# Seven products of quarters in place of eight in the input projection of the fourth gated network

**Profile.** How to read it: one execution, slowest core, us unless ns; L and a number is a source line. 1 busy time by engine, 2 the same in 40 slices (tenths; PEclk the granted TensorE clock), 3 DMA queues, 4 the chain that set the end, 5 groups by cost and what they waited for, 6 DMA issues and landing times. The chain is left out here.

```text
span 2809.4 us, 34056 instructions
## 1 busy us (share of the span) xinstructions
PE 2789.1 (99%) x13588; PEld 2317.0 (82%) x13588; DVE 1480.1 (53%) x2015; ACT 1002.6 (36%) x1159; POOL 39.3 (1%) x77
## 2 busy tenths in 40 slices
PE   9999999999999999999999999999999999999998
PEld 7888887788888888888877888888898988888888
DVE  7774356557753477533665444435555543633333
ACT  4222237432222322223555322324543432422222
POOL 0000000000000000000000000000000000000000
PEclk9999999999999999999999999999999999999999
DMA  5442232134432244223211322224321122222222
GB/s 177 153 137 98 98 131 65 45 120 142 149 105 105 105 145 147 104 105 108 59 48 60 120 90 105 90 105 150 112 79 66 46 81 99 91 90 93 101 103 77
DMA packets 69040, 288.27 MB, mean 103 GB/s; under 512 B 7680, under 2 KB 30336, under 8 KB 40528
## 3 DMA queue, kind: packets, MB, share of 16 engines
q1 hardware_dynamic: 60480, 257.18, 26.4%
q0 software_dynamic: 8032, 29.37, 3.2%
q10 hardware_dynamic: 432, 0.36, 0.0%
HBM read 284.78 MB, written 2.10 MB: 102 GB/s over the span
## 5 line engine op out<-in xcount | busy, mean ns | idle before, releaser
L1259 DVE TENSOR_TENSOR sb_WL<-sb_RAW,sb_WH 128x2048 fp32r<-128x2048 f32 x239 | 547.5, 2291 | 741.7 <-ACT sb_WH L522 741.7
L2211 PE MATMUL PS<-sb_HH,sb_WH 128*128 128x512 f32 (+1 forms) x2296 | 898.5, 391 | 4.6 <-DVE sb_HL L1278 1.8
L2213 PE MATMUL PS<-sb_HH,sb_WL 128*128 128x512 f32 (+1 forms) x2296 | 890.8, 388 | 0.0
L2212 PE MATMUL PS<-sb_HL,sb_WH 128*128 128x512 f32 (+1 forms) x2296 | 890.8, 388 | 0.0
L522 ACT ACTIVATE sb_WH<-sb_RAW 128x2048 fp32r<-128x2048 f32 x238 | 455.4, 1914 | 787.6 <-PE PS L2213 781.6
L2211 PEld LDWEIGHTS PS<-sb_HH,sb_WH 128*128 128x128 f32 x2296 | 431.4, 188 | 98.4 <-issue 5.8
L2212 PEld LDWEIGHTS PS<-sb_HL,sb_WH 128*128 128x128 f32 x2296 | 431.6, 188 | 89.7 <-issue 2.4
L2213 PEld LDWEIGHTS PS<-sb_HH,sb_WL 128*128 128x128 f32 x2296 | 431.5, 188 | 88.9
L2211 PE MATMUL PS<-ff_GH,sb_WH 128*128 128x512 f32 (+1 forms) x924 | 350.6, 379 | 0.0
L2212 PE MATMUL PS<-ff_GL,sb_WH 128*128 128x512 f32 (+1 forms) x924 | 350.2, 379 | 0.0
L2213 PE MATMUL PS<-ff_GH,sb_WL 128*128 128x512 f32 (+1 forms) x924 | 350.2, 379 | 0.0
(11 more groups left out here) (404 smaller groups left out, 2517.9 us busy)
## 6 DMA issues: line engine op xcount, KB each, us to landing
sb_RAW<-in_weights SPq DMA_DIRECT2D x221, 1024.0 KB, 4.8
ff_ADAW<-in_w_ada POOLq DMA_DIRECT2D x48, 512.0 KB, 4.0
sb_RAW<-in_weights SPq DMA_DIRECT2D x39, 512.0 KB, 5.2
out_t<-sb_XT SPq DMA_DIRECT2D x8, 256.0 KB, 2.4
sb_XT<-in_x SPq DMA_DIRECT2D x3, 512.0 KB, 8.8
sb_RAW<-in_weights SPq DMA_DIRECT2D x4, 256.0 KB, 4.0
b_CT<-in_ctx POOLq DMA_DIRECT2D x1, 1024.0 KB, 5.3
hy_BD<-in_c_gates POOLq DMA_DIRECT2D x1, 512.0 KB, 3.4
```

The costliest lines, as they stand in the source:

```text
L1259: dve.tensor_tensor(WL[slot][:, :], RAW[slot][:, :], f32(WH[slot][:, :]), ALU.subtract).then_inc(*T["w_lo"].up())
L2211: pe.matmul(out, wh, xh, start=start, stop=False)
L2212: pe.matmul(out, wh, xl, start=False, stop=False)
L2213: return pe.matmul(out, wl, xh, start=False, stop=stop)
```

**Timings so far.**

- median of 3 runs: 2810.04 us (2809.08 to 2812.15)
- the profiled execution's own time: 2811.03 us
- its span: 2809.4 us
- PE (TensorE matmul) busy: 2789.1 us, 99%
- PEld (weight load) busy: 2317.0 us, 82%
- DVE (VectorE) busy: 1480.1 us, 53%
- ACT (ScalarE) busy: 1002.6 us, 36%
- POOL (GpSimd) busy: 39.3 us, 1%
- mean granted TensorE clock: 0.998

**Computes.**

```python
def _swiglu(h, w_in, w_out):
    a, b = jnp.split(h @ w_in, 2, axis=-1)
    return (jax.nn.silu(a) * b) @ w_out
...
        x = x + 0.5 * _swiglu(_rmsnorm(x, ffn_norm[layer, 1]), ffn_w_in[layer, 1], ffn_w_out[layer, 1])
```

**Modification.** In the fourth network the 16 units of pairs 2 to 9 are cut in quarters: two halves `m` of the 256 features, two halves `e` of the 1024 rows; the activations in two halves `e` of rows and two halves `a` of the 512 tokens. The 2x2 product of quarters is made of seven products (the Winograd form of Strassen's scheme) in place of eight. A product is now 4 row blocks x 3 matmuls with 256 tokens each, 84 matmuls a unit; before, a unit was 48 matmuls with 512 tokens. For that:

- GpSimd makes four sums of weight quarters per unit (128 x 512 floats each), in place in `RAW`, each from the one before; it also makes the four sums of activation quarters once, and multiplies the SiLU by the inverse RMS (128 x 1024) once a pair.
- ScalarE rounds the four sums too (and copies the first product out of PSUM), VectorE takes the low parts of the three weight quarters that are used as they are and of the four sums, and joins the seven products from PSUM (four or five additions a unit).
- The products of a unit lie in four half-filled or filled banks; a pair uses all eight. `SH`/`SL` (the first three sums' parts) have one buffer.
- The gated result is kept in float32 (`GF`); its high and low parts are made behind the pairs, from pair 10 on.
- Semaphores that were used once are put together in two (`dve_once`, `act_once`), in the same order, elsewhere in the kernel.

```diff
+SEVEN = (3,)
+SEVEN_PAIRS, SEVEN_UNITS = range(2, 10), 16
...
+        WK = layout("wk", [("WK", [P, 8, SC], F32)])["WK"]
+        SIL7 = WK[:, 4:8, :].rearrange("p (m a) c -> p m (a c)", m=2)
...
+        GF = layout("gf", [("GF", [P, FT, S], F32)])["GF"]
+        glh = layout("glh", [("GLO", [P, FT, S], F32R), ("GHI", [P, FT, S], F32R)])
+        sv = layout("sv", [("HOLE", [P, 6, S], F32), ("TF", [P, 4, 4, SC], F32), ("HG", [P, KT, S], F32), ("TH", [P, 4, 4, SC], F32R),
+                           ("TL", [P, 4, 4, SC], F32R), ("SH", [P, 3, 4, P], F32R), ("SL", [P, 3, 4, P], F32R)])
+        GLO, GHI, TF, HG, TH, TL = glh["GLO"], glh["GHI"], sv["TF"], sv["HG"], sv["TH"], sv["TL"]
...
+        def sum_raw(u, q):
+
+            return quarter(RAW, u, *((1, 1), (1, 0), (0, 0), (0, 1))[q])
...
+            def seven_sums(n):
+
+                def silu_over_rms(i):
+                    pool.wait_ge(T["silu_ready"].sem, 22 * n + 2 * i + 2)
+                    pool.tensor_tensor(SIL7, SIL7, over(SIL7, RINV[:, :]), ALU.mult).then_inc(*T["q_silu"].up())
+
+                pool.wait_ge(T["q_hi"].sem, 69 * nth(n) + 1)
+                for t, (a, b) in enumerate(((tokens_of(HG, 0, 1), tokens_of(HG, 0, 0)), (tokens_of(HG, 1, 1), TF[:, 0, :, :]),
+                                            (tokens_of(HG, 1, 1), tokens_of(HG, 0, 1)), (tokens_of(HG, 1, 0), TF[:, 1, :, :]))):
+                    if t in (1, 3):
+                        pool.wait_ge(T["q_sum"].sem, 68 * nth(n) + t)
+                    pool.tensor_tensor(TF[:, t, :, :], a, b, ALU.subtract).then_inc(*T["q_sum"].up())
+                for k in range(SEVEN_UNITS):
+                    u = U_FFN[n] + 4 + k
+                    a11, a12, a21, a22 = (quarter(RAW, u, m, e) for m in range(2) for e in range(2))
+                    pool.wait_ge(T["q_raw"].sem, 32 * nth(n) + 2 * k + 1)
+                    pool.tensor_tensor(a22, a21, a22, ALU.add).then_inc(*T["q_sum"].up())
+                    pool.wait_ge(*q_sums(n, k, 0))
+                    pool.tensor_tensor(a21, a11, a21, ALU.subtract).then_inc(*T["q_sum"].up())
+                    pool.wait_ge(T["q_raw"].sem, 32 * nth(n) + 2 * k + 2)
+                    pool.wait_ge(*q_sums(n, k, 1))
+                    pool.tensor_tensor(a11, a22, a11, ALU.subtract).then_inc(*T["q_sum"].up())
+                    pool.wait_ge(*q_sums(n, k, 2))
+                    pool.tensor_tensor(a12, a12, a11, ALU.subtract).then_inc(*T["q_sum"].up())
+                    if k >= 2 and k % 2 == 0:
+                        silu_over_rms(k // 2 + 1)
+                silu_over_rms(SEVEN_PAIRS[-1])
...
+                def sums_high(k, q):
+
+                    act.wait_ge(*q_sums(n, k, q))
+                    if k and q < 3:
+                        act.wait_ge(*q_prods(n, k - 1, q + 1))
+                    act.activation(sum_high(u0 + 4 + k, q), sum_raw(u0 + 4 + k, q), ACT.Copy).then_inc(*T["q_hi"].up())
+
+                def first_product(i, s):
+
+                    act.wait_ge(*q_prods(n, 2 * (i - 2) + s, 0))
+                    if s or i > 2:
+                        act.wait_ge(*(q_posts(n, i, 1) if s else q_posts(n, i - 1, 6)))
+                    act.activation(WK[:, 0, :], PS[:, 2 * s + 1, 0:SC], ACT.Copy).then_inc(*T["q_copy"].up())
...
+                for t in range(KT):
+                    last = act.activation(HG[:, t, :], XT[:, t, :], ACT.Copy, scale=gain_of(name, t))
+                last.then_inc(*T["q_hi"].up())
+                split(u0 + 2)
+                silu(0)
+                split(u0 + 3)
+                for t in range(4):
+                    act.wait_ge(T["q_sum"].sem, 68 * nth(n) + t + 1)
+                    act.activation(TH[:, t, :, :], TF[:, t, :, :], ACT.Copy).then_inc(*T["q_hi"].up())
+                split(u0 + 4)
+                silu(1)
+                for q in range(4):
+                    sums_high(0, q)
+                for i in SEVEN_PAIRS:
+                    k = 2 * (i - 2)
+                    split(u0 + 2 * i + 1)
+                    first_product(i, 0)
+                    for q in range(4):
+                        sums_high(k + 1, q)
+                    split(u0 + 2 * i + 2)
+                    first_product(i, 1)
+                    if i < SEVEN_PAIRS[-1]:
+                        sums_high(k + 2, 0)
+                    silu(i)
+                    if i < SEVEN_PAIRS[-1]:
+                        for q in range(1, 4):
+                            sums_high(k + 2, q)
...
+                def raw_low(k):
+
+                    u = u0 + 4 + k
+                    dve.wait_ge(T["w_hi"].sem, u + 1)
+                    dve.tensor_tensor(quarter(WL, u, 1, 1), quarter(RAW, u, 1, 1), f32(quarter(WH, u, 1, 1)), ALU.subtract).then_inc(*T["q_raw"].up())
+                    lo, raw, hi = (w[u % 2][:, :].rearrange("p (k c) -> p k c", c=UC)[:, :, 0:P] for w in (WL, RAW, WH))
+                    dve.tensor_tensor(lo, raw, f32(hi), ALU.subtract).then_inc(*T["q_raw"].up())
+
+                def sums_low(k, q):
+
+                    u = u0 + 4 + k
+                    dve.wait_ge(*q_highs(n, k, q))
+                    dve.tensor_tensor(sum_low(u, q), sum_raw(u, q), f32(sum_high(u, q)), ALU.subtract).then_inc(*T["q_lo" if q < 3 else "w_lo"].up())
+
+                def joined(i, s):
+
+                    b = 2 * s
+                    near = PS[:, b, :].rearrange("p (h c) -> p h c", h=2)
+                    far = PS[:, b + 4:b + 6, :].rearrange("p b (h c) -> p (b h) c", h=2)
+                    c = [GF[:, 2 * i + m, SC * a:SC * a + SC] for m in range(2) for a in range(2)] if s else [WK[:, 4 + j, :] for j in range(4)]
+                    lower = GF[:, 2 * i + 1, :].rearrange("p (h c) -> p h c", h=2) if s else WK[:, 6:8, :]
+                    at, post = 4 * s, T["q_post"]
+                    dve.wait_ge(T["q_copy"].sem, 16 * nth(n) + 2 * (i - 2) + s + 1)
+                    dve.wait_ge(T["visit_done"].sem, u0 + 2 * i + s + 1)
+                    if s:
+                        dve.wait_ge(*q_posts(n, i, 4))
+                    else:
+                        dve.wait_ge(T["g_mul"].sem, 22 * n + 2 * i)
+                        if i > 2:
+                            dve.wait_ge(*q_posts(n, i - 1, 9))
+                    if s:
+                        dve.tensor_tensor(WK[:, 1, :], near[:, 0, :], WK[:, 0, :], ALU.add).then_inc(*post.up())
+                        dve.tensor_tensor(c[0], near[:, 1, :], WK[:, 0, :], ALU.add).then_inc(*post.up())
+                        at += 1
+                    else:
+                        dve.tensor_tensor(WK[:, 1:5:3, :], near, over(near, WK[:, 0, :]), ALU.add).then_inc(*post.up())
+                    dve.wait_ge(*q_posts(n, i, at + 1))
+                    dve.tensor_tensor(WK[:, 2:4, :], far[:, 1:3, :], over(far[:, 1:3, :], WK[:, 1, :]), ALU.add).then_inc(*post.up())
+                    dve.wait_ge(*q_posts(n, i, at + 2))
+                    dve.tensor_tensor(lower, far[:, 0:2, :], over(far[:, 0:2, :], WK[:, 3, :]), ALU.add).then_inc(*post.up())
+                    dve.tensor_tensor(c[1], far[:, 3, :], WK[:, 2, :], ALU.add).then_inc(*post.up())
+
+                def scaled_seven(i):
+
+                    dve.wait_ge(*q_posts(n, i, 4))
+                    dve.tensor_tensor(SIL7, SIL7, over(SIL7, RINV[:, :]), ALU.mult).then_inc(T["a_ready"].sem, 2)
+
+                def gated_seven(i):
+
+                    dve.wait_ge(*q_posts(n, i, 9))
+                    dve.wait_ge(T["q_silu"].sem, 8 * nth(n) + i - 1)
+                    g = GF[:, 2 * i:2 * i + 2, :]
+                    dve.tensor_tensor(g, g, SIL7, ALU.mult).then_inc(T["g_mul"].sem, 2)
...
+                raw_low(0)
+                scaled(1)
+                for q in range(4):
+                    sums_low(0, q)
+                for i in SEVEN_PAIRS:
+                    k = 2 * (i - 2)
+                    if i > 2:
+                        joined(i - 1, 1)
+                    else:
+                        gated(1)
+                    raw_low(k + 1)
+                    if i > 2:
+                        gated_seven(i - 1)
+                    for q in range(4):
+                        sums_low(k + 1, q)
+                    joined(i, 0)
+                    if i < SEVEN_PAIRS[-1]:
+                        raw_low(k + 2)
+                        scaled_seven(i)
+                        for q in range(4):
+                            sums_low(k + 2, q)
+                    else:
+                        scaled_seven(i)
+                        split(u0 + 20)
+                joined(9, 1)
+                split(u0 + 21)
+                gated_seven(9)
+                low_g(0, 3)
+                scaled(10)
...
+                def product(out, wh, wl, xh, xl):
+
+                    for k in range(4):
+                        last = three(out, wh[:, k, :], wl[:, k, :], xh[:, k, :], xl[:, k, :], k == 0, k == 3)
+                    return last
...
```

(161 more changed lines are left out.)

78 lines of the change are left out of this document (41 added, 37 removed).

**Forecast.** TensorE bounded the kernel before; afterwards the chain of 11.0 us a unit exceeds TensorE's 10.1. The stage takes 179 us against 185, less about 1.5 us at the start: some 4 us saved, 2806 us, range 2795 to 2823.

**After the run.** Slower: a run takes 1.1% more time than it did.

The changed kernel takes 2841.09 us (median of 5 runs, 2839.52 to 2841.18) against 2810.04 us of the kernel before in the same comparison: a ratio of 1.0107, with a 95% interval from 1.0096 to 1.0118, so 31 us slower. The profiled execution's span is 2839.4 us.

What follows compares the result with a forecast made beforehand.

Steps and rivals of the forecast that it cites:

- TensorE's own gain: In the seven-product units, TensorE needs 10.1 us a unit instead of 10.9; never kept waiting, 16 units give 12.8 us back.
- A gap of 1.5 us at the start: At the start of the pairs, eight gain copies ahead of unit 2's high part (5 us) cost about 1.5 us.
- one chain over VectorE, GpSimd and ScalarE: Per unit, joining (2.5 us), 0.6 us parts, four sums (5.4 us) and semaphores follow one another: 10.2 us.
- the interference: GpSimd and VectorE disturb each other under the sums of each unit: 0.5 to 1 us added, 11.0 us a unit.
- a VectorE operation that took 0.48 us alone and 0.80 beside GpSimd: Earlier profile rows cited as evidence that both engines disturb each other, ahead of adding 0.5 to 1 us a unit.
- The way to the other side: GpSimd and VectorE practically exclude each other at the memory: chain 11.9 us a unit, kernel 2818 us; slower by over 0.2%: 0.31.
- the gain comes mostly from the first two units: First two units, prepared ahead while pair 1 is multiplied, bring most of the gain: stage 179 us against 185.

**Why the prediction was wrong.**

The kernel became slower because GpSimd's new operations and those of VectorE that have both operands in the SBUF run one after the other and not beside each other. So VectorE was full: it showed as busy for 144 of 150 us, and TensorE waited for it. With GpSimd about as long at work but only writing zeros, VectorE was busy for 115 of these 150 us and the kernel took 2797.8 us; with the sums replaced by subtractions of their size in a buffer that nothing else used, it took 2841.0; and the change as made takes 2841.1. These 43 us come with GpSimd's reads: with copies, which read one tensor, in place of the zeros it took 2835.2. The prediction was 2806 us, with a range to 2823 that did not hold the result.

1. *TensorE's own gain, 12.8 us over 16 units, since a matmul of 256 tokens costs 0.120 us and not half of 0.227.* Right. With GpSimd silenced to 8 columns per operation the kernel took 2798.1 us, 11.6 less than the kernel before, and TensorE had no gap in the seven-product units.

2. *A gap of 1.5 us at the start, since eight gain copies come ahead of the third unit's high part.* Right in size: TensorE waited 1.35 us there in the changed kernel. But VectorE's low part of a whole unit just ahead of it took 2.79 us beside GpSimd's sums of activations in place of 2.29, and the next one 3.05. So about 0.5 of the 1.35 us was already the clash.

3. *The work of a unit is one chain over VectorE, GpSimd and ScalarE, with four sums estimated at 1.35 us each, 10.2 us without interference.* A sum alone took 1.30 us. The chain's length was not measured by itself, but such a chain could be borne: with GpSimd writing for 1.38 us at each of the four places, TensorE stayed busy for 150 of 150 us.

4. *Half a microsecond to one for the interference, 11.0 us a unit.* This is the step that failed: the unit measured 13.3 us, and the 16 units 204 us (1614.9 to 1818.9) where 16 x 10.9 = 174 were needed before. VectorE's low parts of 512 columns took 1588 ns on the mean in place of 689, its operations of 1024 columns 2179 and 2151 in place of 1217. Over the network that is 48 x 0.90 + 16 x 0.86 + 8 x (0.96 + 0.93) = 72 us more on VectorE. The idle time that it would have had, 35 of 150 us or 37 us in 16 units of 10.1, hides half of that, and some 8 us of idle time were left to it even so (6 of 150 us). By this estimate 72 - 37 + 8 = 43 us, which is what lies between this kernel and the one whose GpSimd only wrote. GpSimd's sums were drawn out too, from 1.30 to 1.85 us on the mean.

5. *The size of that term, taken from a VectorE operation that took 0.48 us alone and 0.80 beside GpSimd.* The 0.5 to 1 us don't follow from it: at 0.80 for 0.48, the 4 us of VectorE's work that the prediction put under the sums would have grown by 2.7 us, and 10.2 + 2.7 = 12.9 us a unit, an estimate, is near the measured 13.3. Nor was it a slower rate. In the meeting that the prediction used, GpSimd's operation ran from 2444.64 to 2445.37 and VectorE's from 2444.86 to 2445.66, so that it ended 0.29 us after GpSimd's. The trace of the kernel before has two more meetings of the same two lines:

```profile
2436.31 0.85 POOL L510 TENSOR_TENSOR sb_HT<-pz_XG,sb_RINV 128x256 f32<-128x256 f32 x1 [1.94 <-DVE sb_HL L1359]
2436.49 0.96 DVE L1359 SCALAR_TENSOR_TENSOR sb_HL<-sb_HT,sb_MOD,sb_HH 128x256 fp32r<-128x256 f32 x1
...
2442.62 0.75 POOL L510 TENSOR_TENSOR sb_HT<-pz_XG,sb_RINV 128x256 f32<-128x256 f32 x1 [3.13 <-DVE sb_HL L1359]
2442.97 0.67 DVE L1359 SCALAR_TENSOR_TENSOR sb_HL<-sb_HT,sb_MOD,sb_HH 128x256 fp32r<-128x256 f32 x1 [0.44 <-ACT sb_HH L600]
```

   VectorE started 0.18, 0.22 and 0.35 us after GpSimd and took 0.96, 0.80 and 0.67 us, but each time it ended 0.27 to 0.29 us after GpSimd's end. That is a wait until the other is through. One row alone didn't show it; the three together do. Such a wait depends on how long the *other* instruction is, and the new ones are longer: 1.30 us for 512 columns, 2.40 for 1024. So the two engines' times were to be added. With the durations measured since, 7.75 us of VectorE a unit, four times 1.30, and half of 2.40 for the SiLU's product give 14.2 us. Measured: 13.3. The difference is about what overlaps when the turn changes, some 0.14 us each time and eight to ten times a unit (estimated from the rows). The 2.4 us a unit of joining out of PSUM are not what makes it smaller: GpSimd stands idle during them, since its first sum waits for a low part that VectorE makes behind them.

6. *The way to the other side was named rightly, GpSimd and VectorE practically exclude each other, but priced at 11.9 us a unit and 2818 us.* This is what happened, and it was 23 us dearer, for the reason of point 5: the price went over the chain alone, and left out that all of VectorE's work of the unit with two SBUF operands queues with the sums.

7. *That the gain comes mostly from the first two units, which are prepared ahead.* It was lost again: the first three seven-product units did run without a gap of TensorE (the first wait, of 2.57 us, ends at 1647.82), and from then on every pair, at 13.3 us a unit, cost about 4.8 us more than in the kernel before.

The page "GPSIMD Engine Reference" of the Trainium skill, section "Specifications", says that GpSimd's SBUF interfaces are shared with VectorE and contend with VectorE instructions that have two SBUF inputs. The traces agree (689 to 1588 ns for such instructions), and show besides that the second instruction waits until the first has ended, that one tensor read by GpSimd is enough (1607 ns at the median beside copies), and that GpSimd's zeros, which read nothing, do not touch it (689 ns).

What was not the cause. The place of the data: the same subtractions in an unused buffer gave the same 2841.0 us. TensorE's clock: it was granted 0.93 of full in the window, since it fell to 1.2 GHz (0.50) after waits of TensorE, as in the first of these two stretches, behind the wait of 2.57 us (TensorE's busy time and matmuls, granted clock, DMA share, GB/s):

```profile
core 0: us, PE busy (x), PEclk, DMA share, GB/s
1648.00:1650.00 2.00, 2.00 (x10) 0.50 0.00 0
...
1654.00:1656.00 2.00, 2.00 (x19) 1.00 0.59 135
```

TensorE's waits in the network, from 1580 to 1845 us (us in total, times, longest), add up to 29.8 us, where the kernel before had none:

```profile
PE PS L2498 <- DVE gf_GF L1728: 22.6, 7, 3.3
PE PS L2498 <- DVE wk_WK L1721: 3.9, 5, 2.0
PE PS L2498 <- DVE sb_WL L1688: 2.0, 5, 0.4
PE PS L2498 <- DVE wk_WK L1665: 1.3, 1, 1.3
```

With the 12.8 us that the smaller products save, some 15 of the 31.7 us that the network lost remain. The lower clock accounts for most of them: a granted clock of 0.93 over the 150 us and of 0.97 over the 55 us behind them is some 12 us, an estimate; it is also why TensorE's busy time did not fall. Yet the clock did not set the pace: in the 150 us of the window VectorE, the full engine, waited for other engines 1.5 us in all, always for ScalarE and never for TensorE, and with GpSimd writing only, the clock is back at 1.00. No run held the clock up by itself; that the fall follows from the waits is read from these rows. The volume of work on VectorE alone: moving GpSimd's sums and product to it, which the profile showed as 96% busy, made the kernel 19 us faster than the change as made (2822.1 us), since 144 us of "busy" contained the waits for GpSimd. But it also shows that the change cannot be saved that way: at 23.66 us a pair VectorE is still slower than the 21.8 of the kernel before.

**What to carry to other kernels.**

Work given to an idle GpSimd was not free for a VectorE that reads two SBUF tensors: add the durations of both engines' reading instructions in the stage to the rest of VectorE's, and compare that sum, not each engine, with the time of the engine that bounds. A busy row can be waiting: compare the duration of the same form with and without company, and a stretched instruction's end with the end of the other engine's, over several meetings. And Strassen's eighth of the multiplications is to be priced by the rate of the smaller matmuls first (here 7% of a unit was left of 12.5%), then by seven low parts in place of four and nine additions out of PSUM per pair.

**What the runs showed of the hardware.**

- GpSimd's reads and VectorE's two-operand reads of the SBUF alternated by whole instructions, in either order, with 0.13 to 0.18 us of overlap at a change of turn: a VectorE operation of 0.69 us took 1.55 us (the median) beside sums of 1.30, and up to 2.67 beside one of 1024 columns; a GpSimd sum took up to 2.21 us beside a VectorE operation of 1.22. Which buffers they read made no difference.
- VectorE's operations with one operand in PSUM were not held up: two of them took 1.27 us together beside GpSimd's 4.30 us operation, and 1.28 us in the kernel before, where GpSimd did nothing. The timeline of the changed kernel at the activations' sums:

```profile
1589.59 4.30 POOL L535 TENSOR_TENSOR sv_TF<-sv_HG,sv_TF 128x1024 f32<-128x1024 f32 x1
...
1588.87 2.79 DVE L1416 TENSOR_TENSOR sb_WL<-sb_RAW,sb_WH 128x2048 fp32r<-128x2048 f32 x1 [11.95 <-ACT sb_WH L608]
1591.59 1.27 DVE L1665 TENSOR_TENSOR wk_WK<-PS,sb_RINV 128x512 f32<-128x512 f32 x2
```

- GpSimd wrote zeros in 1382 ns for 1536 columns and 105 ns for 8, and VectorE's low parts kept their 689 ns beside the longer ones.
- Matmuls that follow each other, with other weights each time, started 0.120 us apart with 256 columns and 0.227 us with 512, at a granted clock of 1.00.
